# Expert weights in three loads a matrix instead of four

### What does this kernel compute?

```python
D_MODEL, N_EXPERTS, EC_CAPACITY = 1024, 16, 2
D_FF = 2816
cap = EC_CAPACITY * n_ // N_EXPERTS                      # 34
g, idx = lax.top_k(jnp.swapaxes(aff, 1, 2), cap)
xs = jax.vmap(lambda ub, ib: ub[ib])(u, idx)
hid = (jax.nn.silu(jnp.einsum('becd,edf->becf', xs, w_gate))
       * jnp.einsum('becd,edf->becf', xs, w_up))
y = jnp.einsum('becf,efd->becd', hid, w_down) * g[..., None].astype(h.dtype)
return jnp.zeros_like(h).at[jnp.arange(b_)[:, None, None], idx].add(y)
```

### Which lines change?

From the second expert on each matrix comes in three loads, of slots 0 to 2, 3 to 5 and 6 to 7, instead of four of two slots each. A load is issued when TensorE has used all the slots in its place, and TensorE waits at slots 0, 3 and 6 (in down, at the first row tile that reaches into slots 0, 3 and 6). The first expert's loads and the last expert's down matrix stay as they were, but for the semaphores that they count on.

```diff
@@ -278,6 +278,8 @@
         rate_cols = stat[:, 6:9]
         SLOT_COLS = slice(384, 386)
         PAIRS = ESLOTS // 2
+        GROUPS = [(0, 3), (3, 6), (6, 8)]
+        GROUP_AT = {first: n for n, (first, _) in enumerate(GROUPS)}
         AHEAD_SLOT = ESLOTS // 2
         ahead = z((ESLOTS - AHEAD_SLOT) * DFF, 0)
         mem_squares = z(KT * 256, 12288)
@@ -356,7 +358,7 @@
         c_index = {key: k for k, key in enumerate(C_CHUNKS)}
         A_USES = [len([k for k in range(NA) if k % CSLOTS == s]) for s in range(SLOTS)]
 
-        B_USES = [(3 * EXP - (s >= PAIRS - 2) if s < PAIRS else 1) if s < ESLOTS else 0 for s in range(SLOTS)]
+        B_USES = [3 * EXP, 3 * EXP, 3 * EXP - 2, 3, 2] + [1 if s < ESLOTS else 0 for s in range(PAIRS + 1, SLOTS)]
 
 
         LAST_ROWS = (FT - 1) * D
@@ -366,7 +368,7 @@
 
         def pair_landed(eng, e, g, use):
 
-            eng.wait_ge(landed(g), 16 * (A_USES[g] + 3 * e + use - (g >= PAIRS - 2)))
+            eng.wait_ge(landed(g), 16 * (A_USES[g] + (3 * e + use - (g >= PAIRS - 2) if g < PAIRS - 1 else 2 + (e == EXP - 1))))
 
         class Projections:
 
@@ -581,6 +583,10 @@
             def pair_load(name, e, g):
                 sp.dma_start(pair_slot(g), rows_of(name, e)[:, 2 * g * DFF:2 * (g + 1) * DFF]).then_inc(landed(g), 16)
 
+            def group_load(name, e, n):
+                first, end = GROUPS[n]
+                sp.dma_start(W[:, first * DFF:end * DFF], rows_of(name, e)[:, first * DFF:end * DFF]).then_inc(landed(n), 16)
+
             def kv_load(piece):
 
                 L, q = piece // 4, piece % 4
@@ -591,7 +597,7 @@
 
                 src = rows_of("w_down", EXP - 1)
                 at = 2 * (PAIRS - 2) * DFF
-                sp.dma_start(W[:, at:at + DFF], src[:, at:at + DFF]).then_inc(landed(PAIRS - 2), 16)
+                sp.dma_start(W[:, at:at + DFF], src[:, at:at + DFF]).then_inc(landed(2 * (PAIRS - 2)), 16)
                 sp.dma_start(W[:, at + DFF:at + 2 * DFF], src[:, at + DFF:at + 2 * DFF]).then_inc(landed(2 * (PAIRS - 2) + 1), 16)
                 g = PAIRS - 1
                 sp.wait_ge(S("up_used"), 8 * EXP)
@@ -608,13 +614,18 @@
 
             def rest_of_expert(e):
                 next_kv_load(e - 1, "down")
-                for g in range(PAIRS):
-                    sp.wait_ge(S("gate_used"), 8 * e + 2 * g + 2)
-                    pair_load("w_up", e, g)
+                for n, (_, end) in enumerate(GROUPS):
+                    sp.wait_ge(S("gate_used"), 8 * e + end)
+                    group_load("w_up", e, n)
                 next_kv_load(e, "gate")
+                if e < EXP - 1:
+                    for n, (_, end) in enumerate(GROUPS):
+                        sp.wait_ge(S("up_used"), 8 * e + end)
+                        group_load("w_down", e, n)
+                    return
                 for g in range(PAIRS):
                     sp.wait_ge(S("up_used"), 8 * e + 2 * g + 2)
-                    if e == EXP - 1 and g == PAIRS - 2:
+                    if g == PAIRS - 2:
                         last_down_load()
                         break
                     pair_load("w_down", e, g)
@@ -651,10 +662,9 @@
             sp.wait_ge(S("up_used"), ESLOTS)
             kv_load(0)
             for e in range(1, EXP):
-                for g in range(PAIRS):
-
-                    sp.wait_ge(S("down_used"), 8 * e - 8 + 2 * g + 2)
-                    pair_load("w_gate", e, g)
+                for n, (_, end) in enumerate(GROUPS):
+                    sp.wait_ge(S("down_used"), 8 * e - 8 + end)
+                    group_load("w_gate", e, n)
                 rest_of_expert(e)
 
 
@@ -1246,8 +1256,10 @@
                         w = ahead[:, (s - AHEAD_SLOT) * DFF:(s - AHEAD_SLOT + 1) * DFF]
                     elif e == 0 and s == 1:
                         pe.wait_ge(S("half_landed"), 16)
-                    elif s % 2 == 0:
+                    elif e == 0 and s % 2 == 0:
                         pair_landed(pe, e, s // 2, use)
+                    elif e and s in GROUP_AT:
+                        pair_landed(pe, e, GROUP_AT[s], use)
                     w = w.rearrange("p (f j) -> p f j", j=FT)
                     for c, (lo, hi) in enumerate(HCHUNKS):
                         for half in range(2):
@@ -1316,11 +1328,15 @@
                         pe.wait_ge(S("norm_rstd"), 1)
                     rows_to_features()
                 pairs = 0
+                down_starts = [0, 2, 4, 6] if e in (0, EXP - 1) else [first for first, _ in GROUPS]
                 for j in range(FT):
                     if j < HF and j % 4 == 0:
                         pe.wait_ge(S("hidT_taken"), 3 * e + j // 4 + 1)
-                    while pairs <= DOWN_SLOT[j] // 2:
-                        pair_landed(pe, e, pairs, 3)
+                    while pairs < len(down_starts) and down_starts[pairs] <= DOWN_SLOT[j]:
+                        if e == EXP - 1 and pairs == PAIRS - 2:
+                            pe.wait_ge(landed(2 * pairs), 16 * (A_USES[2 * pairs] + 2))
+                        else:
+                            pair_landed(pe, e, pairs, 3)
                         pairs += 1
                     if e == EXP - 1:
                         if DOWN_SLOT[j] == 2 * (PAIRS - 2) + 1:
```

### What did one profiled run look like?

One profiled execution on the slowest core, in us unless ns is written; L12 is line 12 of the kernel. 1 busy time (PEld: TensorE's weight loads), 2 busy tenths in 40 slices (PEclk: granted clock), 3 DMA queues, 4 the chain that ended last, 5 costly groups with the idle time before them and its releaser, 6 DMA issues.

```text
span 2222.6 us, 27210 instructions
## 1 busy us (share of the span) xinstructions
PE 2093.5 (94%) x12048; PEld 1308.0 (59%) x12048; DVE 776.8 (35%) x1125; ACT 627.7 (28%) x988; POOL 44.8 (2%) x74
## 2 busy tenths in 40 slices
PE   9999999899898998989899899889999999999999
PEld 9987443333333443334343333327988998988997
DVE  8984211011010111111011011016666565876553
ACT  6664100000000000000000000005555444965442
POOL 3201000000000000000000000000000000000000
PEclk9999999999999999999999999999999999999999
DMA  7529999999999999999999999997444656554653
GB/s 235 173 86 377 421 429 430 428 430 428 430 430 425 430 429 430 428 431 428 429 430 428 431 429 429 430 427 259 152 152 152 214 197 196 174 172 150 197 190 114
DMA packets 146095, 725.21 MB, mean 326 GB/s; under 512 B 8630, under 2 KB 106346, under 8 KB 119482
## 3 DMA queue, kind: packets, MB, share of 16 engines
q1 hardware_dynamic: 144792, 721.47, 81.0%
q0 software_dynamic: 640, 1.37, 0.2%
q10 hardware_dynamic: 546, 0.63, 0.1%
HBM read 722.38 MB, written 1.07 MB: 326 GB/s over the span
## 4 chain that ended last, share of the span: by engine, by line
PE 69%; DMA 27%; DVE 2%; ACT 1%; SPq 1%; issue 0%; DVEq 0%; ACTq 0%
PE bank L1379 24%; PE bank L1254 18%; DMA weight_ring<-in_w_up_dram 9%; DMA weight_ring<-in_w_gate_dram 9%; DMA weight_ring<-in_w_down_dram 7%; PE bank L1334 6%; PE bank L1221 5%; PE bank L872 4%; PE bank L1410 3%; PE bank L1185 1%; PE bank L1071 1%; PE bank L1309 1%; PE bank L1596 1%; PE bank L1726 1%; PE bank L1619 1%; PE bank L1358 1%
## 5 line engine op out<-in xcount | busy, mean ns | idle before, releaser
L1254 PE MATMUL bank<-weight_ring,arena 128*64 128x506 f32 x3024 | 634.9, 566 | 62.9 <-DMA weight_ring<-in_w_up_dram 40.7
L1254 PEld LDWEIGHTS bank<-weight_ring,arena 128*64 128x64 f32 x3024 | 221.9, 135 | 460.4 <-issue 374.4
L1334 PE MATMUL bank<-weight_ring,arena 128*64 128x512 f32 x1408 | 318.5, 602 | 47.0 <-DMA weight_ring<-in_w_down_dram 47.0
L2871 DVE TENSOR_TENSOR weights_ring<-weight_ring,weights_ring 128x2048 fp32r<-128x2048 f32 x110 | 249.7, 2289 | 126.3 <-ACT weights_ring L2158 126.1
L1379 PE MATMUL bank<-input_high,weights_ring 128*128 128x256 f32 x1920 | 245.7, 280 | 0.8 <-issue 0.8
L1334 PEld LDWEIGHTS bank<-weight_ring,arena 128*64 128x64 f32 x1408 | 98.1, 138 | 247.6 <-issue 180.7
L1379 PEld LDWEIGHTS bank<-input_high,weights_ring 128*128 128x128 f32 x1920 | 232.0, 188 | 3.2 <-issue 2.7
L2158 ACT ACTIVATE weights_ring<-weight_ring 128x2048 fp32r<-128x2048 f32 x109 | 205.8, 1908 | 60.7 <-DMA weight_ring<-in_w_ffn_down_dram 41.1
L2828 DVE TENSOR_TENSOR arena<-arena,bank 128x512 f32<-128x512 f32 x48 | 33.0, 688 | 500.2 <-PE bank L1221 500.2
L2054 ACT ACTIVATE arena<-bank 128x506 f32<-128x506 f32 (+1 forms) x48 | 23.5, 562 | 399.0 <-PE bank L1254 399.0
L1379 PE MATMUL bank<-input_low,weights_ring 128*128 128x256 f32 x960 | 130.9, 278 | 0.0
(11 more groups left out here) (427 smaller groups left out, 2078.9 us busy)
## 6 DMA issues: line engine op xcount, KB each, us to landing
weight_ring<-in_w_down_dram SPq DMA_DIRECT2D x62, 2816.0 KB, 21.8
weight_ring<-in_w_up_dram SPq DMA_DIRECT2D x61, 2816.0 KB, 19.5
weight_ring<-in_w_gate_dram SPq DMA_DIRECT2D x60, 2816.0 KB, 18.9
weight_ring<-in_w_ffn_gu_dram SPq DMA_DIRECT2D x44, 1024.0 KB, 5.1
weight_ring<-in_w_ffn_down_dram SPq DMA_DIRECT2D x22, 1024.0 KB, 4.9
weight_ring<-in_w_in_dram SPq DMA_DIRECT2D x16, 1024.0 KB, 6.3
arena<-in_w_xkv_dram SPq DMA_DIRECT2D x8, 2048.0 KB, 20.2
weight_ring<-in_ab_w_in_dram SPq DMA_DIRECT2D x12, 1024.0 KB, 8.0
```

Of the source, the lines that this page charges most:

```text
L1254: last = pe.matmul(bank[first_bank + c][MPAD * half:MPAD * half + MPAD, 0:(hi - lo) * HF], xs3[:, s, :], w[:, lo:hi, HF * half:HF * half + ...
L1334: last = pe.matmul(bank[6][MPAD * half:MPAD * half + MPAD, :], hidT[:, at:at + MPAD], W[:, j * D + 512 * half:j * D + 512 * half + 512], s ...
L2871: dve.tensor_tensor(low_slot(k), raw_slot(k), high_slot(k), ALU.subtract).then_inc(S("weights_low"), 1)
```

### How fast was the old version?

| | |
|---|---|
| time, median of 3 runs | 2229.68 us (2220.01 to 2231.13) |
| the profiled execution's own time | 2224.37 us |
| its span in the profile | 2222.6 us |
| TensorE busy | 2093.5 us (94%) |
| weight loads of TensorE (beside its matmuls) | 1308.0 us (59%) |
| VectorE, ScalarE, GpSimd busy | 776.8, 627.7, 44.8 us |
| matmuls of gate and up (L1254) | 634.9 us busy, 3024 recorded |
| matmuls of down (L1334) | 318.5 us busy, 1408 recorded |
| DMA traffic | 725.21 MB, mean 326 GB/s |
| pair loads of gate, up, down | 60, 61, 62 loads of 2816 KB; median 18.9, 19.5, 21.8 us from issue to landing |
| chain that ended last, shares | TensorE 69%, DMA 27% |

### What did the forecast say?

The prediction took the weight stream to bound the kernel from about 200 to 1496 us. From 2229.7 us it took 3 to 4 us for saved load costs, nothing for a dry queue: 2226 us, with 2214 to 2238 holding 8 in 10.

### What happened to the run time?

The kernel needs nearly the same time, 0.45% more.

The kernel after the change took 2236.74 us (median of 14 runs, 2230.61 to 2243.86) against 2228.14 us of the kernel before (14 runs in the same comparison): a ratio of 1.0045, with a 95% interval of 1.0036 to 1.0054. It is slower by 8.6 us by the medians and by 10 us by the ratio, a little under half a per cent. The profiled execution took 2235.89 us.

The account below looks back on a forecast made before the run.

Parts of the forecast that it names:

- within 0.5%: Whole kernel: time stays within 0.5% of the kernel before, chance 0.77; faster by more 0.14, slower by more 0.09.
- the weight stream bounds this phase: About 200 to 1496 us: bytes over rate set the end, at 422 to 430 GB/s, unless the queue runs dry.
- TensorE's waits become fewer and longer, but stay hidden behind the stream: the last bytes land as before: Expert phase: TensorE's longer waits add no time, since the last down keeps its small loads.
- The later release still finds some 6 and 2 us queued: From 700 to 1400 us and at expert 1: 8.7 and 4.7 us queued, less about 2.5 us for one slot.
- the 4.7 us read ahead of expert 1: Where expert 1 begins: quickest landing 11.4 us, a pair's own time 6.7 us, so 4.7 us of work lay ahead.
- The sum: Whole kernel: 2229.7 us less 3 to 4 us gives 2226 us.
- A gain of at most 5.6 us for the fixed cost of 44 loads: Experts 1 to 15: 44 fewer loads save at most 0.13 us each, 5.6 us in all, half counted.
- The price: Fixed cost per load: 422 against 430 GB/s, 6.83 against 6.71 us a pair, at most 0.13 us each.
- The named way to the other side: Weight stream: later release and larger wait run the queue dry, 0.5 us for each of 44 matrices, +22 us, 2252 us.

Follow-up runs that it names:

- base: Against the kernel before: five loads a matrix, each issued once its own slots are free and waited for at its first slot; 2231.09 us, ratio 1.0017.

### Why was the prediction wrong?

It forecast 2226 us, a gain of 3 to 4 us. The measured 2236.74 us lie near the upper end of its range of 2214 to 2238 us, and the ratio of 1.0045 just inside the case "within 0.5%" that it held likeliest, but the time moved the other way: the change costs 8.6 us. That the range held the time is no sign that the mechanism was right.

The main cause is two effects of the change that meet. TensorE now waits at the start of gate for three slots to land instead of two: about 4.5 us at ten of the experts, where no wait at gate had been longer than 2.9 us. After that wait its granted clock is at the lower of its two levels, 1.2 GHz (0.50 from 353 to 357 us at expert 2), and the first slot of gate takes 4.0 to 5.0 us instead of 2.6. So it frees that slot up to 2.4 us later, at a moment when the next load already waits for three free slots instead of two and finds less work in the queue. The stream then runs below its rate (404 and 403 instead of 430 GB/s from 370 to 390 us), and most of what such a stream loses shows in the time: work far behind the experts began 7.2 us later. Giving TensorE 3.4 us of idle matmuls inside each of these ten waits, with the same loads, releases and waits for them, kept the clock at 1.00 there. It brought the time to 2231.12 us, from 1.0045 to 1.0012 of the time before, and the stream from 427, 424 and 427 back to 429, 428 and 429 GB/s (300 to 700, 700 to 1100, 1100 to 1400 us).

The Trainium skill describes this fall of the clock in "TensorE: Matmul & The Clock Gate", section "HAM oscillation — how this bites in real kernels": a wait for a transfer between tiles can put the engine back at half rate, so that each tile starts slow. The trace agrees: 4.96 us at expert 2 against 2.60 for the same twelve matmuls.

Point by point:

- That the weight stream bounds this phase: right. A loss of rate showed up in the time: 2, 5 and 2 GB/s less over three stretches of 400, 400 and 300 us are some 8 us of stream, and one long piece of work behind the experts began 7.2 us later. The Trainium skill gives 435 GB/s as the ceiling of the fabric ("DMA: Bandwidth & Descriptors", Specifications). The 429 to 430 GB/s of the trace agree with a stream that had next to nothing to win.
- "TensorE's waits become fewer and longer, but stay hidden behind the stream: the last bytes land as before": this is the step that failed. The waits did become fewer and longer, 34 instead of 72, at about the same total of 100 us. Taken alone that cost little: with the coarser waits but early loads (in five loads a matrix) the kernel took 2231.46 us, 0.4 us above the same five loads issued and waited for one by one (2231.09 us), at a mean clock of 0.978. What the step missed is that a longer wait changes the engine's speed afterwards, and that TensorE, off the path, decides when slots come free. The kernel before had a sign of it: behind a wait of 6.44 us twelve such matmuls took 4.96 us, at a mean clock of 0.71 from 710 to 720 us.
- "The later release still finds some 6 and 2 us queued": too much. The forecast took a load's own time at the stream's rate off its landing time and read all the rest as queued work. After the change the first three-slot load, at expert 1, was issued when the DMA engines stood at a share of 0.04, and it still landed only after 12.5 us, while its own time is 10.1 us (1.5 times 6.7). So by this one load some 2.4 us of a landing are not queued work. By this estimate the 4.7 us read ahead of expert 1 were 2.3, less than the 2.5 us that the later release takes, and there the queue ran dry: DMA shares of 0.46, 0.27 and 0.04 in three successive microseconds. From 700 to 1400 us the quickest three-slot load landed after 14.2 us, 1.7 us above 12.5 where 6 had been forecast. With later loads alone, again in five a matrix, the kernel took 2233.27 us, 2.2 us above its base: by itself the smaller backlog cost little.
- The sum put both costs, the later release and the longer waits, at nothing. In five loads a matrix the later release cost 2.2 us and the coarser waits 0.4 us (both 1.0024 of the time before, against 1.0017 of the base, so neither is clear of the noise), and both together 6.5 us by the ratios (1.0046; 2238.38 us). That kernel has no three-slot load, so the size of the load is not what did it. That the two cost more together than their sum is supported by the profiles (work behind the experts began 2.3 us later, 0.2 us sooner and 8.0 us later than in the base), but is at the edge of the noise in the times. Both shorten the queue: the first two-slot load of up landed after 19.7 us in the base, 17.3 with later loads, 14.3 with coarser waits and 12.4 with both.
- A gain of at most 5.6 us for the fixed cost of 44 loads, of which half was counted: not seen. With the clock kept up by filled waits, three loads a matrix ran at about the rate of the four before (428 to 429 GB/s) and took 1.0012 of their time. The price was misread, too: it took 422 GB/s from 200 to 250 us as the rate of mostly one-slot loads, but of the ring's loads issued in that stretch two hold one slot and five hold two, and the same loads ran at 426 GB/s in the profile after.
- The named way to the other side, a queue run dry by 0.5 us for each of 44 matrices, had the right kind of loss and too large a one: 8.6 us over 44 matrices are 0.2 us for each. Nor is it spread over all of them, since filling ten waits took most of it away. The fall of the clock was not in it.

What stays open: whether the one gap of the stream ahead of expert 1 costs anything. With that gate matrix put back to four loads the kernel took 2236.98 us, no gain, with an interval that would hide up to 3 us; with the waits filled and the gap still there, that long piece of work behind the experts began only 0.6 us later than before the change. How a short queue turns into lost rate was not shown either: with the waits filled the quickest landing from 700 to 1400 us was 13.7 us, no longer than the 14.1 us after the change, at the full rate. Which microseconds of short supply come back later was not tried, nor was the remaining 0.12% of the kernel with filled waits taken apart; the later release alone, at 2.2 us, would be about that much.

### What carries over to other kernels?

Where a stream sets the time, cutting it into fewer and larger pieces changes two things at once: space is given back later, and the engine that waits does so in longer pieces. Look at what that engine's clock does after the longest new wait, and follow the slower work to the loads that it releases. Two costs that were each small while the queue had slack (2.2 and 0.4 us here, within the noise) were a loss together (6.5 us), so price the backlog with both in it.

### What did the runs show that was not expected?

- The granted clock fell with no cost clear of the noise when loads were released early: a mean of 0.978, and a ratio of 1.0024 against 1.0017 with the waits not lengthened. A low clock in the profile is not in itself a loss.
- A share of 1.00 of busy DMA engines did not mean full supply. At that share the stream ran at 424 GB/s over 400 us after the change, and at 429 before.
- Far behind the experts, one unbroken stretch of 1193 matmuls of unchanged code took 165.97 us in the profile of the kernel before and 170.15 us in those of the changed kernel and of all six experiments, at a granted clock of 1.00. A step of 4.2 us in untouched code is half of the measured loss of 8.6 us, so the difference of the two profiled spans (11.4 us) was not the effect of the change. Its cause was not looked for.
